# Four PSUM banks for the dense projections and three for the recurrences, in place of three and four

## What was changed

The first ring gets four banks and the second three. The state outputs behind the last pair move with the second ring, and VectorE's `differences` gets a wait for its own instructions of the chunk before.

```diff
-        for order, ring in ((RING_F, banks[0:3]), (RING_C, banks[3:7]), (RING_T, [pt])):
+        for order, ring in ((RING_F, banks[0:4]), (RING_C, banks[4:7]), (RING_T, [pt])):
...
-                i = e.transpose(banks[3][0:64, hh * 128:(hh + 1) * 128], hT_f[:, hh, :], ident_f[:, :])
+                i = e.transpose(banks[4][0:64, hh * 128:(hh + 1) * 128], hT_f[:, hh, :], ident_f[:, :])
...  (likewise banks[4] to banks[5] and banks[5] to banks[6], here and in their copies)
             def differences(c):
                 e.wait_ge(*cum.at(c))
+                if c:
+                    e.wait_ge(*dif.at(c - 1, 1))
```

More of the change, by code:

```diff
@@ L779, in tensor_program @@
             for cc in range(4):
-                i = mm(banks[4][0:4, cc * 128:(cc + 1) * 128], xbc_raw[:, cc, 0:4], ident_f[:], True, True)
+                i = mm(banks[5][0:4, cc * 128:(cc + 1) * 128], xbc_raw[:, cc, 0:4], ident_f[:], True, True)
             i.then_inc(*stt_pe.up("c0"))
             for cc in (4, 5):
-                i = mm(banks[5][0:4, (cc - 4) * 128:(cc - 3) * 128], xbc_raw[:, cc, 0:4], ident_f[:], True, True)
+                i = mm(banks[6][0:4, (cc - 4) * 128:(cc - 3) * 128], xbc_raw[:, cc, 0:4], ident_f[:], True, True)
             i.then_inc(*stt_pe.up("c1"))
@@ L1425, in vector_program @@
             e.tensor_copy(out=hout.rearrange("p (g hh) n -> p hh g n", g=2),
-                          in_=banks[3][0:64, :].rearrange("p (hh g n) -> p hh g n", hh=4, g=2)).then_inc(*stt_dve.up("h"))
+                          in_=banks[4][0:64, :].rearrange("p (hh g n) -> p hh g n", hh=4, g=2)).then_inc(*stt_dve.up("h"))
             e.wait_ge(*stt_pe.at("c0"))
-            e.tensor_copy(out=cst1, in_=banks[4][0:3, :]).then_inc(*stt_dve.up("c0"))
+            e.tensor_copy(out=cst1, in_=banks[5][0:3, :]).then_inc(*stt_dve.up("c0"))
             e.wait_ge(*stt_pe.at("c1"))
-            e.tensor_copy(out=cst2, in_=banks[5][0:3, 0:256]).then_inc(*stt_dve.up("c1"))
+            e.tensor_copy(out=cst2, in_=banks[6][0:3, 0:256]).then_inc(*stt_dve.up("c1"))
             x_phase(NSC)
```

## What the kernel has to compute

```python
hn = rmsnorm(x, norm_g)
q, k, v, g, a_lr, z, xbc, dt_raw, gate_a, gate_b = split(hn @ w_in)
o, S_new = gla_recurrence(q, k, v, log_sigmoid(a_lr @ w_a2 + b_a2) / 16, S0)  # in chunks
o = rmsnorm(o, gla_norm_g) * silu(g)
xs, B, C = split(silu(causal_conv(xbc, buf, conv_w, conv_b)))
y, h_new = ssd_recurrence(xs, softplus(dt_raw + dt_bias), A, B, C, h0)        # in chunks
y = rmsnorm((y + d_skip * xs) * silu(z), ssd_norm_g)
merged = sigmoid(gate_a) * (o @ w_br_gla) + sigmoid(gate_b) * (y @ w_br_ssd)
out = rmsnorm(x + merged @ w_out, final_norm_g)
```

## The kernel as it stood

| what | value |
|---|---|
| median of three runs | 704.9 us (704.69 to 706.43) |
| profiled execution, its own time | 707.98 us |
| profiled span, slowest core | 706.4 us (cores 700.9 to 706.4) |
| TensorE matmul busy | 557.8 us, 79% |
| TensorE weight load busy | 396.3 us, 56% |
| VectorE busy | 474.9 us, 67% |
| ScalarE busy | 334.3 us, 47% |
| GpSimd busy | 161.0 us, 23% |
| chain that ended last | PE 37%, DVE 25%, issue 14%, DMA 10%, ACT 7% |

### One profiled run, no edit

How to read it: one execution, slowest core, us unless ns; L and a number is a source line. 1 busy time by engine, 2 the same in 40 slices (tenths; PEclk the granted TensorE clock), 3 DMA queues, 4 the chain that set the end, 5 groups by cost and what they waited for, 6 DMA issues and landing times.

```text
span 706.4 us, 14361 instructions; the slowest of 8 cores (700.9 to 706.4 us)
## 1 busy us (share of the span) xinstructions
PE 557.8 (79%) x4375; PEld 396.3 (56%) x4375; DVE 474.9 (67%) x1045; ACT 334.3 (47%) x813; POOL 161.0 (23%) x244
## 2 busy tenths in 40 slices
PE   1558593797679794997969895988599889898994
PEld 0445251675546673665746673766466666665571
DVE  4636465679747985688847995699568976755324
ACT  3465345554365345463465546545546455532221
POOL 4200200522301321022200442033302330231222
PEclk9859787799969897898979997999889999999998
DMA  8999994111022201140023111221022110102301
GB/s 157 151 192 151 168 160 94 48 36 40 19 61 90 75 32 32 53 142 17 22 61 102 64 32 45 88 94 44 19 68 82 46 47 1 61 7 73 120 2 63
DMA packets 30506, 50.50 MB, mean 71 GB/s; under 512 B 5946, under 2 KB 17821, under 8 KB 30432
## 3 DMA queue, kind: packets, MB, share of 16 engines
q1 hardware_dynamic: 14768, 35.38, 15.7%
q0 software_dynamic: 15664, 14.21, 15.5%
HBM read 50.63 MB, written 13.26 MB: 90 GB/s over the span
## 4 chain that ended last, share of the span: by engine, by line
PE 37%; DVE 25%; issue 14%; DMA 10%; ACT 7%; POOL 3%; DVEq 1%; ACTq 0%; POOLq 0%
PE pb L453 35%; DMA w_in_bf<-w_in 10%; DVE caccs L1082 7%; DVE yx L1074 3%; DVE og L1082 2%; DVE tg L1082 2%; DVE caccs L1079 2%; PE pt L476 1%; ACT xn L792 1%; DVE CsT L1074 1%; DVE xw L1074 1%; DVE yx L1079 1%; ACT sqj L792 1%; POOL mrgT L1511 1%; DVE smp L1082 1%
## 5 line engine op out<-in xcount | busy, mean ns | idle before, releaser
L453 PE MATMUL pb<-xnT,w_in_bf 128*128 128x256 bf16 (+1 forms) x1728 | 217.1, 279 | 23.7 <-DVE ygT L1082 8.1
L453 PEld LDWEIGHTS pb<-xnT,w_in_bf 128*128 128x128 bf16 (+1 forms) x1728 | 170.4, 100 | 59.4 <-issue 29.8
L453 PE MATMUL pb<-w_in_bf,xnT 128*128 128x512 bf16 (+1 forms) x512 | 96.2, 328 | 12.0 <-ACT tg L792 12.0
L1082 DVE SCALAR_TENSOR_TENSOR caccs<-xbc_raw,prm,caccs 128x256 f32<-128x256 f32 x144 | 83.7, 581 | 15.9 <-DVE caccs L1082 0.5
L1511 POOL TENSOR_TENSOR mrgT<-tg 128x256 bf16<-128x256 f32 x64 | 47.3, 738 | 159.9 <-DVE tg L1082 154.2
L453 PE MATMUL pb<-wout,mrgT 128*128 128x512 bf16 x256 | 68.2, 428 | 1.9 <-POOL mrgT L1511 1.8
L453 PEld LDWEIGHTS pb<-w_in_bf,xnT 128*128 128x128 bf16 x512 | 40.3, 99 | 50.8 <-issue 17.0
L1082 DVE SCALAR_TENSOR_TENSOR tg<-tg,pb 128x512 f32<-128x512 f32 x64 | 43.8, 684 | 27.9 <-PE pb L453 22.0
L792 ACT ACTIVATE tg<-pb 128x512 f32<-128x512 f32 x64 | 37.8, 591 | 46.0 <-PE pb L453 36.5
L1074 DVE TENSOR_TENSOR xnT<-pt,prm 128x1024 bf16<-128x1024 bf16 x16 | 19.6, 1222 | 49.9 <-PE pt L476 49.9
L453 PE MATMUL pb<-ogT,wbrg 128*128 128x256 bf16 x256 | 39.2, 277 | 14.9 <-DVE tg L1082 14.2
(11 more groups left out here) (219 smaller groups left out, 995.8 us busy)
## 6 DMA issues: line engine op xcount, KB each, us to landing
xb<-xp SPq DMA_DIRECT2D x32, 512.0 KB, 4.1
yp<-xb SPq DMA_DIRECT2D x16, 512.0 KB, 3.1
w_in_bf<-w_in POOLq DMA_DIRECT2D x7, 1024.0 KB, 41.5
wout<-w_out POOLq DMA_DIRECT2D x2, 1024.0 KB, 39.3
w_in_bf<-w_in POOLq DMA_DIRECT2D x2, 768.0 KB, 16.3
ebn<-sgla SPq DMA_DIRECT2D x5, 256.0 KB
glas<-ebn SPq DMA_DIRECT2D x5, 256.0 KB
ebn<-sssm SPq DMA_DIRECT2D x5, 256.0 KB
```

The costliest lines, as they stand in the source:

```text
L453: return e.matmul(out, lhsT=lhsT, rhs=rhs, start=start, stop=stop)
L1082: return e.scalar_tensor_tensor(out=out, in0=in0, scalar=scalar, in1=in1, op0=op0, op1=op1)
```

## Measured

New time over old: 1.0693, so slower.

The changed kernel took 754.84 us (median; 752.97 to 756.94) beside 704.9 us (704.69 to 706.43) for the kernel before on the same chip. The ratio, which need not be exactly the quotient of two medians, is 1.0693, 95% interval 1.0671 to 1.0715. That is some 49 us more, 5 us beyond the upper end of the predicted range. All times and ratios leave out executions in a slower state of the chip, in which the cores of a die run at a lower granted clock.

The account below looks back on a forecast made before the run. VectorE was taken to bound the middle of the run, TensorE following in program order with some slack. Some 6.5 pairs at 5 us, or 32 us, less 5 us for the fourth bank gives 27: 731 us, range 715 to 750.

Parts of the forecast that it names:

- Which wait arises, and how long: At h in the second ring: takes o's bank, waits until VectorE has written og, 7.2 us even chunk, 4.1 us odd.
- What a pair of chunks loses: TensorE's work behind h and later ring waits: 2.5 to 9 us lost a pair, in the middle 5 us.
- more if the wait lowers the clock: Gate and branch behind h: they fill 2.8 us up to the convolution, longer at a lowered clock; no separate size given.
- How many pairs: Over the whole run: the loss per pair was counted for some 6.5 pairs.
- What the fourth projection bank gives: TensorE's waits for projection banks: a fourth bank moves such a wait one item later, gaining about 5 us in all.
- The recurrences' other new waits: Scores product sc and attention product a: wait for later ScalarE reads of the odd chunk's sums, 0.5 to 2 us per pair.
- The sum: Whole kernel: 5 us for each of some 6.5 pairs, or 32 us, less 5 us, gives 27 us lost.

## Afterwards

### Why the prediction named the right cause and too small a size

The main cause of the measured outcome: with three banks dealt in turn to o, kv, y, h, the item h (the SSD state product) lands on the bank of o (the GLA output) and must wait until VectorE has read o to write og. TensorE stood still 85.1 us in 16 such waits, and since its program is in order, the gate product that VectorE needs soon after og stood still with it. Giving h the bank of kv, with the four and three banks left as they were, brought the time from 1.069 to 0.996 of the kernel before; adding this one wait to the kernel before, with no bank moved, gave 1.067 (755.22 us) against 1.069 for the change.

- *Which wait arises, and how long:* right. The prediction read 7.2 us in the even chunk and 4.1 us in the odd one from the distance of h and og in the trace before; measured were 7.25 and 4.31 us in the same pair.
- *What a pair of chunks loses (the kernel works its tokens in 8 pairs, 0 to 7):* mis-sized, and this is the step that failed. The prediction gave the wait of h 1.5 to 4 us in an even chunk and 0.5 to 3 in an odd one, and with 0.5 to 2 us for other waits of the ring 2.5 to 9 us a pair, in the middle 5. Measured were 8.3 us a pair in pairs 1 to 6; the wait of h alone, added to the kernel before, cost 7.2 us a pair there, over the upper end of its two terms, which make 2 to 7 us together. Two things were wrong in them. The slower clock behind the wait was named ("more if the wait lowers the clock") but got no price of its own. And the odd chunk was made cheaper because h waits less there, while what VectorE lacks is the gate and branch work that TensorE still has to do behind og, however long it stood still before: VectorE waited 3.60 us behind h's wait of 7.25 us, and 3.90 us behind that of 4.31 us. With TensorE kept busy during the wait by unneeded matmuls, so that its clock stayed up, VectorE's wait there was 1.5 us in all but one of the eleven chunks so treated, half a microsecond above the 1.0 us that the prediction's own numbers give (2.8 us of gate and branch, less 1.8 us until VectorE wants them), and a pair lost 4.6 us: the other 3.7 us are the clock. The trace before had shown this price: after a wait of 3.54 us it has four 256-column matmuls at 1.01 us, where they take 0.60 us elsewhere.
- *How many pairs:* about six and a half were counted; six lose. Pair 7 waits 0.70 and 1.96 us only, and pair 0 grew 1.3 us for 12.7 us of waits.
- *What the fourth projection bank gives:* 5 us were credited. It is worth 4.4 us once h no longer waits (0.9959 with four banks against 1.0021 with three), but nothing that the intervals resolve while h does: 1.067 with three projection banks and the wait, 1.069 with four. The two lines of 21.6 and 14.8 us in which TensorE waited for projection banks vanish after the change and give nothing back; VectorE is then the one that waits, 66.8 in place of 22.0 us for TensorE at the product of gate and branch. Even with h on another bank TensorE's idle time for the most part only moved, to its waits ahead of transposes.
- *The recurrences' other new waits:* the prediction gave 0.5 to 2 us a pair for sc and the attention product behind ScalarE's reads. A wait for these reads is there (11.9 us in all, in 8 times), but the smaller ring without h's wait costs 0.21% (0.09 to 0.33), about 1.5 us over the whole kernel, where 0.5 to 2 us in 6.5 pairs would be 3 to 13 us: this term was too large.
- *The sum:* 6 pairs of 8.3 us and no credit give 50 us in place of 6.5 of 5 us less 5. The range, too, was narrower than its own terms: 6.5 pairs at 9 us, less the 5, would have reached 758 us, and the measured 754.84 us lies inside that.

Pair 1 loses 14.6 us on core 0 where pairs 2 to 6 lose about 6 to 8 us. A part of this isn't h's wait: with h on the bank of kv and four projection banks, pair 1 takes 80.3 in place of 75.8 us and pair 0 only 76.9 in place of 80.9, so that some 4 us have moved from pair 0 into pair 1. With the wait alone, and the banks as in the kernel before, pair 1 loses 8.7 us. Beside the first of these two runs the changed kernel loses 10.1 us in pair 1; its granted clock over that pair was 0.79, where the kernel before had 0.90, and with TensorE kept busy it lost 8.8 in place of 14.6 us. Why work moves between these pairs with the fourth bank wasn't taken apart.

### What to carry to other kernels

When banks are dealt in turn, write down for every item which reader it waits for at the new length of the ring, and compare that reader's time in the trace with the time at which the item ran; a ring can be long enough on average and still tie one item to the latest reader there is. Here a different bank for one item was worth far more (1.069 to 0.996 of the kernel before, by an edit that also moved a few items behind it) than the bank that was added (0.6%). Don't price such a wait by its length, but by what the engine that is waited for wants next: waits of 7.25 and 4.31 us cost VectorE about the same. And price a new idle stretch of TensorE twice: the wait itself, and the matmuls behind it at half clock, if the trace shows such a fall after waits of that length.

### What the runs showed of the hardware

In pairs 1 to 6 each wait of 4.3 to 7.3 us ahead of h was followed by matmuls at the slow pace (h took 0.58 or 0.59 us, at full clock 0.38). Where it was read by stretches, in pair 3, the granted clock went from 1.00 to 0.50, and the fall came during the wait, not at its start; 16 matmuls behind such waits took 3.0 to 3.6 in place of 1.91 us. The length of the wait alone doesn't tell: behind waits of 0.70 and 1.96 us in pair 7, h and the 16 matmuls ran at full clock (0.38 and 1.91 us), but behind one of 2.24 us in pair 0, h took 0.58 us at 0.50; and in the run with the wait alone the clock fell a little after a wait of 1.95 us in pair 7, and the 16 matmuls took 3.07 us. Matmuls on unneeded data kept the clock at 1.00 through the wait and took some 19 us off a kernel that did more work, so that about 40% of the wait's price went without shortening it.
